# Modulation as per-partition columns, and eight projection tiles mixed into the attention pairs, in a hybrid decoder layer

## The chip, the cores and the metric

One Trainium2 chip, eight cores, one program. Each core takes 256 of the 2048 prompt tokens and one of the eight decode samples. The metric is the device time of the slowest core in microseconds (us); the median of three runs of the kernel before is 411.03.

## The reference

One layer (DEPTH is 1) of a mixer with four branches, in float32, cut to what matters here:

```python
mod = silu(c) @ w_ada + b_ada
shift, scale, gate = split(mod, 3)
h = rmsnorm(x) * norm_g * (1 + scale) + shift
z = h @ w_in                          # 14 parts: pu pg dq dk dv dg ch cb cc cg sq sk sv sg
A = pool_mix(pu)                      # windows 2, 4, 8, 16, then a 64 x 64 map per group
B = dilated_attention(dq, dk, dv)     # 6 heads, dilations 1, 4, 16, mixed by their weights
C = cb * conv3(cc * ch)
D = window_attention(sq, sk, sv)      # 4 heads, 2 key heads, window 128, sinks
y = concat(A*silu(pg), B*silu(dg), C*silu(cg), D*silu(sg))
x = rmsnorm(x + gate * (y @ w_out)) * final_g
```

The same is done for 2048 prompt rows and for eight samples with caches; keys, values and states are outputs too.

## The kernel before

All matrix work keeps float32 accuracy by three products: each operand is split into a high part (ScalarE casts it to float32r) and a low part (the rest, by VectorE, here and there GpSimd), and `three` multiplies hi by hi, hi by lo and lo by hi (L658 to L660). Small products take plain float32, which leaves two records a matmul in the trace.

**Start.** `strips` (L675) forms 512 columns of mod in four 32-row strips, `part` adds them up and `spread` (L684) broadcasts the row to 128 partitions; `scale_chunk` makes the scale rows. x is normalised and scaled by rows (L1241), then turned by eight transpositions (`x_turn`, L704). w_ada comes in twelve halves of 1 MB through two buffers, x in eleven tiles through four.

**Value stage.** For each of eleven x tiles: ScalarE casts h high (`high_part`), VectorE subtracts (`low_part`), TensorE makes the V rows (`values`), ScalarE moves them to v_stage and GpSimd stores them to v_dram. Between tiles stand strips 2 to 5, `sample_row` (L691, the shift row and the samples' scale) and two spreads for the gate.

**Projections.** `project(t)` goes through 26 tiles of 128 output columns in the order of PROJ, each in one to four groups of 260 to 354 tokens, on two alternating banks; a group has 24 matmuls. The weights of a tile arrive in one of two buffers w_raw (SyncE, L514) and are split (L1019, L1275) into a ring of three; a load waits for the split two tiles before. The shift enters as a column of its own (`shift_column`). Convolution, pool sums and the sample's attention (`decode`, ten steps) stand between the last tiles. After dk2, GpSimd loads V back in the layouts of the dilations, and adds vb to all of it (L616).

**Attention.** Units are a head and a half of the tokens; two make a pair, six dilated pairs (1024 logits a row) and four window pairs (448). `slot(j)` on each engine does scores of pair j (L803), turns the probabilities of earlier units (L817), weighs V (L842 to L844 or L834 to L837), turns the result (L857). VectorE makes the logits (L1444) and scales the result (L1462), ScalarE takes exponentials and copies turned probabilities. Through the slots run nine W_out tiles: VectorE multiplies each with the gate (`scale_out`, L1285), both split it; GpSimd forms the sample's output row with it as s_acc (L647 to L653).

**Output.** `last_slots` holds all 36 products of the output (4 banks x 9 tiles, three matmuls each) beside the last attention; `sample_out` (L919) closes the sample's row. VectorE adds x (L1622), ScalarE squares (L1174) and takes the root, VectorE finishes (L1617), SyncE stores.

The order of every engine is written out by hand; semaphores alone join them.

## Time and profile before

| | us |
|---|---|
| median of 3 runs (lowest, highest) | 411.03 (407.69, 412.83) |
| span of the profiled execution, slowest core | 408.5 |
| other cores' spans | 396.2 to 405.5 |
| TensorE busy | 358.5 |
| VectorE, ScalarE, GpSimd busy | 179.8, 141.0, 94.1 |
| span beside the median | 2.5 less |

The profiled execution's own time isn't given with the page, so its span stands for it. Read the stages along TensorE: start to 39, values to 113, projections to 280, attention to about 367, output to 402, the last rows to 408.5.

### The profile page before, as it was taken

The numbers are of one execution on the slowest core, as the hardware profiler recorded it, in microseconds if no ns is written. First come the engines' busy times: TensorE is split into PE (matmuls) and PEld (weight loads), VectorE is DVE, ScalarE is ACT, GpSimd is POOL, SyncE is SP. The second block draws the span as 40 slices with busy tenths as digits, with TensorE's granted clock in tenths as the row PEclk, the third lists the DMA queues.
The fourth block names the chain that finished last, engine by engine and source line by source line (L and its number), as shares of the span: only waits on it lengthen the run. The fifth ranks groups of instructions, "written<-read, shape, count | busy, mean of one in ns | idle before, by whom it ended". The sixth has DMA issues, their size and how long they took to land.

```text
span 408.5 us, 5849 instructions; the slowest of 8 cores (396.2 to 408.5 us)
## 1 busy us (share of the span) xinstructions
PE 358.5 (88%) x2372; PEld 300.4 (74%) x2372; DVE 179.8 (44%) x324; ACT 141.0 (35%) x249; POOL 94.1 (23%) x66
## 2 busy tenths in 40 slices
PE   1156989999999999999896959989999798989993
PEld 0005977577589799999895859779888687877682
DVE  2146543722211414023567535564464667571434
ACT  1226552241220322133331154225457457460132
POOL 0005010010010200070796000100219557760000
PEclk9999999999999999998796989999999689566998
DMA  7994898719820422079326933462011311500002
GB/s 205 263 284 185 247 288 220 246 52 285 327 93 0 126 114 99 5 197 321 110 100 73 171 124 133 77 110 97 2 53 53 104 53 53 207 2 0 0 2 103
DMA packets 18371, 52.91 MB, mean 130 GB/s; under 512 B 2711, under 2 KB 3000, under 8 KB 18214
## 3 DMA queue, kind: packets, MB, share of 16 engines
q1 hardware_dynamic: 15544, 43.88, 36.7%
q0 software_dynamic: 2800, 8.65, 7.8%
q8 instruction: 19, 0.31, 0.4%
q14 instruction: 8, 0.07, 0.0%
HBM read 47.97 MB, written 4.57 MB: 129 GB/s over the span
## 4 chain that ended last, share of the span: by engine, by line
PE 68%; DMA 19%; DVE 8%; issue 2%; ACT 2%; SPq 0%; DVEq 0%; ACTq 0%
PE psum L658 15%; PE psum L659 14%; PE psum L660 14%; DMA ada<-w_ada 8%; DMA w_raw<-w_tiles 6%; PE psum L803 5%; PE psum L842 5%; PE psum L817 4%; DMA g_bc<-norm_g 3%; DMA x_in<-x_rows 2%; PE psum L675 2%; DVE w_lo L1275 1%; PE psum L704 1%; PE psum L691 1%; DVE lg L1444 1%
## 5 line engine op out<-in xcount | busy, mean ns | idle before, releaser
L658 PE MATMUL psum<-h_hi_b,w_hi 128*128 128x260 f32 (+3 forms) x288 | 89.0, 309 | 10.1 <-DVE z_c L1365 4.6
L659 PE MATMUL psum<-h_lo_b,w_hi 128*128 128x260 f32 (+3 forms) x288 | 88.1, 306 | 0.0
L660 PE MATMUL psum<-h_hi_b,w_lo 128*128 128x260 f32 (+3 forms) x288 | 87.8, 305 | 0.0
L658 PEld LDWEIGHTS psum<-h_hi_b,w_hi 128*128 128x128 f32 x288 | 58.1, 202 | 12.3 <-DVE w_lo L1275 6.8
L659 PEld LDWEIGHTS psum<-h_lo_b,w_hi 128*128 128x128 f32 x288 | 58.4, 203 | 0.0
L660 PEld LDWEIGHTS psum<-h_hi_b,w_lo 128*128 128x128 f32 x288 | 58.3, 202 | 0.0
L1275 DVE TENSOR_TENSOR w_lo<-w_raw,w_hi 128x1024 fp32r<-128x1024 f32 x26 | 34.1, 1314 | 49.2 <-ACT w_hi L1019 46.2
L1019 ACT CAST w_hi<-w_raw 128x1024 fp32r<-128x1024 f32 x26 | 27.1, 1047 | 37.5 <-DMA w_raw<-w_tiles 19.6
L650 POOL TENSOR_SCALAR w_raw<-w_raw,y_t 128x1024 f32<-128x1024 f32 x8 | 24.4, 3051 | 30.5 <-DVE wo L1285 30.5
L675 PE MATMUL psum<-ada,c_silu 128*32 128x512 f32 x96 | 15.8, 754 | 11.8 <-DMA ada<-w_ada 11.8
L571 POOL DMA_DIRECT2D v_dram<-v_stage x11 | 6.2, 566 | 76.7 <-ACT v_stage L1029 76.7
L842 PE MATMUL psum<-v,p_t 128*128 128x64 f32 x168 | 21.6, 284 | 2.5 <-DVE o_nat L1462 2.5
L842 PEld LDWEIGHTS psum<-v,p_t 128*128 128x128 f32 x168 | 21.2, 204 | 2.7 <-issue 2.7
L1462 DVE TENSOR_SCALAR o_nat<-psum,stats 128x64 f32<-128x64 f32 x20 | 5.7, 284 | 38.1 <-PE psum L837 22.9
L1118 ACT COPY p_t<-psum 128x1024 f32<-128x1024 f32 x12 | 12.1, 1012 | 26.3 <-PE psum L817 26.3
L984 ACT ACTIVATE gate_bc<-x_in 128x1024 f32<-128x1024 f32 (+1 forms) x11 | 11.6, 1059 | 26.5 <-DMA x_in<-x_rows 26.5
L616 POOL TENSOR_TENSOR v<-v,vb 128x1920 f32<-128x1920 f32 (+2 forms) x3 | 17.3, 5781 | 15.2 <-DMA dec_vn<-v_dram 15.2
L817 PE MATMUL psum<-consts,lg 128*128 128x128 f32 (+1 forms) x128 | 20.3, 302 | 0.0
L658 PE MATMUL psum<-wv_hi,h_hi_b 128*128 128x512 f32 (+1 forms) x48 | 20.1, 419 | 0.0
L1103 ACT ACTIVATE lg<-lg,stats 128x1024 f32<-128x1024 f32 (+1 forms) x20 | 19.0, 951 | 1.7 <-DVE stats L1444 1.7
L653 POOL TENSOR_TENSOR s_acc<-s_acc,w_raw 128x1024 f32<-128x1024 f32 x8 | 18.8, 2356 | 0.7
L659 PE MATMUL psum<-wv_lo,h_hi_b 128*128 128x512 f32 (+1 forms) x48 | 19.0, 395 | 0.0
(237 smaller groups left out, 672.4 us busy)
## 6 DMA issues: line engine op xcount, KB each, us to landing
w_raw<-w_tiles SPq DMA_DIRECT2D x26, 512.0 KB, 4.9
ada<-w_ada SPq DMA_DIRECT2D x12, 1024.0 KB, 10.3
x_in<-x_rows SPq DMA_DIRECT2D x10, 512.0 KB, 8.5
w_raw<-w_out SPq DMA_DIRECT2D x9, 512.0 KB, 3.4
w_raw<-w_v SPq DMA_DIRECT2D x4, 512.0 KB, 11.4
consts<-const SPq DMA_DIRECT2D x1, 1947.0 KB, 14.1
v<-v_dram POOLq DMA_DIRECT2D x4, 384.0 KB, 7.9
v<-v_dram POOLq DMA_DIRECT2D x1, 1536.0 KB, 14.0
```

Of the source, the lines that this page charges most:

```text
L650: nc.gpsimd.tensor_scalar(w_raw[r % 2][:], w_raw[r % 2][:], y, None, ALU.mult).then_inc(ys_weighed, 1)
L653: nc.gpsimd.tensor_tensor(s_acc[:], s_acc[:], w_raw[r % 2][:], ALU.add).then_inc(ys_added, 1)
L658: pe.matmul(out, hi, mhi, start=start, stop=False)
L659: pe.matmul(out, hi, mlo, start=False, stop=False)
L660: return pe.matmul(out, lo, mhi, start=False, stop=stop)
L675: m = pe.matmul(psum[32 * c:32 * c + 32, b, :], c_silu[:, 4 * r + c, :], ada[n % 2][:, c, :], start=(r == 0), stop=(r == 1))
L803: m = pe.matmul(psum[r0:r1, b, at:at + k_.shape[-1]], q_, k_, start=True, stop=True)
L817: m = pe.transpose(psum[0:w, 4 + x // 512, x % 512:x % 512 + P], lg[s % 3][:, x:x + w], ident)
L842: pe.matmul(out, pt[:, P * x:P * x + P], v, start=(x == 0), stop=False)
L1019: nc.scalar.copy(dst, raw).then_inc(raw_hi, 1)
L1103: nc.scalar.activation(lg[s % 3][:, 0:u.width], lg[s % 3][:, 0:u.width], ACT.Exp, scale=-1.0, bias=stats[:, c:c + 1], accum_out=stats[:, c ...
L1275: dve.tensor_tensor(dst, raw, hi.bitcast(F32), ALU.subtract).then_inc(raw_split, 1)
```

## The change

- x is only divided by its root mean square before it is turned. `mod_columns` forms the scale and shift as columns: blocks of w_ada as weights, silu(c) as two moving columns. `full_part` multiplies the turned tile by the scale column, back into x_in, and high and low part read from there. Strips and spreads stay for the gate alone; ada gets four buffers, x five.
- PROJ is put in another order: keys, queries and gates first; pu, ch, cc and cb (8 tiles, from MIX on) are projected group by group in the slots 1 to 5 on bank 7, and with them go convolution and pool sums.
- vb is no longer added to the dilations' V by GpSimd, but to their result by VectorE; the stored V gets it late (`own_values`).
- The sample's output row: `sample_parts` takes W_out blocks as weights and one column of y, VectorE adds; GpSimd's products go.
- The output's products for three banks are spread over the slots 7 to 10 (`out_early`), and `sample_out` moves behind out_part(1, 1, 7).

```diff
--- before.py
+++ after.py
...
-             "dk0 dq0 dk1 dq1 dk2 dq2 sk0 sq0 sq1 pu0 pg0 pu1 pg1 ch0 dg0 ch1 cg0 cc0 cg1 cc1 dg1 dg2 sg0 sg1 cb0 cb1".split())
+             ("dk0 dk1 dk2 sk0 dq0 dq1 dq2 sq0 sq1 dg0 dg1 dg2 sg0 sg1 cg0 cg1 pg0 pg1 "
+             "pu0 pu1 ch0 cc0 ch1 cc1 cb0 cb1").split())
...
+MIX = PROJ.index(("pu", 0))
...
+            return n % 2 if n < first_mixed else 7
...
+        MIXED = {1: ((a_(0),), (b_(0),), (a_(1),)),
+                 2: ((b_(1),), (a_(2),), (b_(2),)),
+                 3: ((a_(3),), (b_(3),), (a_(4),)),
+                 4: ((b_(4),), (a_(5),), (b_(5),)),
+                 5: ((pools[0],), (a_(6),), (pools[1], a_(7)))}
+        assert [n for j in MIXED for part in MIXED[j] for n in part] == list(range(first_mixed, len(groups)))
+        SCALED = {PDIL: (0, 1), PDIL + 1: (2, 3), PDIL + 2: (4,), PDIL + 3: (5, 6), PDIL + 4: (7, 8)}
+        OUT_BANK = {(0, 0): 1, (0, 1): 3, (1, 0): 7, (1, 1): 0}
...
+                if 4 <= n < 8:
+                    sp.wait_ge(mod_mm, n // 2 - 1)
+                elif n in (8, 9):
+                    sp.wait_ge(mod_mm, 4)
+                elif n >= 10:
+                    sp.wait_ge(strip_half, n - 9)
...
+                if i >= 5:
+                    sp.wait_ge(h_ready, i - 4)
...
-            for t, n, c in ((v1[:], 5, slice(0, 384)), (v4[:].rearrange("p e b c -> p (e b) c"), 4, slice(0, 384)),
-                            (v16[:], 8, slice(0, 384)), (svt[:, 0:5, :], 5, slice(384, 512))):
-                nc.gpsimd.tensor_tensor(t, t, vb[:, c].unsqueeze(1).broadcast_to([P, n, c.stop - c.start]), ALU.add).then_inc(
-                    v_shifted, 1)
+            nc.gpsimd.tensor_tensor(svt[:, 0:5, :], svt[:, 0:5, :], vb[:, 384:512].unsqueeze(1).broadcast_to([P, 5, P]),
+                                    ALU.add).then_inc(v_shifted, 1)
...
-            pool.wait_ge(ys_ready, 1)
-            for k in range(Y):
-                r = 4 + NT + k
-                pool.wait_ge(raw_loaded[r % 2], 16 * (r // 2 + 1))
-                y = y_t[:, k, OWN:OWN + 1]
-                if k == 0:
-                    nc.gpsimd.tensor_scalar(s_acc[:], w_raw[r % 2][:], y, None, ALU.mult).then_inc(ys_added, 1)
-                else:
-                    pool.wait_ge(wo_scaled, k + 1)
-                    nc.gpsimd.tensor_scalar(w_raw[r % 2][:], w_raw[r % 2][:], y, None, ALU.mult).then_inc(ys_weighed, 1)
-                    pool.wait_ge(ys_weighed, k)
-                    pool.wait_ge(ys_added, k)
-                    nc.gpsimd.tensor_tensor(s_acc[:], s_acc[:], w_raw[r % 2][:], ALU.add).then_inc(ys_added, 1)
...
+            def mod_columns(m):
+
+                for r in range(2):
+                    ada_ready(pe, 2 * m + r)
+                for c in range(4):
+                    at = 2 * (4 * m + c)
+                    for k in range(KD):
+                        mm = pe.matmul(psum[:, 6, at:at + 2], ada[ADA_BUF[2 * m + k // 4]][:, k % 4, P * c:P * c + P],
+                                       c_silu[:, k, 0:2], start=(k == 0), stop=(k == KD - 1))
+                mm.then_inc(mod_mm, 1)
...
             for i in range(11):
                 values(i)
                 if i + 2 < 11:
                     x_turn(i + 2)
-                if i in (1, 3, 6, 8):
-                    strips({1: 2, 3: 3, 6: 4, 8: 5}[i])
-                if i == 4:
-                    pe.wait_ge(part_ready, 4)
-                    for j in range(4):
-                        sample_row(j, j, 68 if j < 2 else 4)
+                if i in (2, 4):
+                    mod_columns(2 if i == 2 else 3)
+                if i in (6, 8):
+                    strips(4 if i == 6 else 5)
...
+            def out_early(k):
+
+                split_done(pe, RAWS - Y + k)
+                if k == 0:
+                    pe.wait_ge(ot_copied, PDIL - 1)
+                for x, first in enumerate((0, 4, 7, 8)):
+                    if k == first:
+                        pe.wait_ge(y_split, x + 1)
+                for b, n in ((0, 0), (0, 1), (1, 0)):
+                    out_part(b, n, k)
+
+            def sample_parts(j):
+
+                for k in scaled(j):
+                    r = 4 + NT + k
+                    pe.wait_ge(raw_loaded[r % 2], 16 * (r // 2 - 1))
+                    if k == 0:
+                        pe.wait_ge(ys_ready, 1)
+                        pe.wait_ge(pt_copied, NDIL)
+                    elif k == scaled(j)[0]:
+                        pe.wait_ge(ot_copied, j - 1)
+                    for c in range(KD):
+                        at = KD * (k % 2) + c
+                        m = pe.matmul(psum[:, 5, at:at + 1], w_raw[r % 2][:, P * c:P * c + P], y_t[:, k, OWN:OWN + 1],
+                                      start=True, stop=True)
+                    m.then_inc(row_mm, 1)
...
             def slot(j):
+
                 if j == 1:
                     turn_probs(0)
                 scores(j)
+                sample_parts(j - 1)
+                mixed(j, 0)
                 if j > 1:
                     turn_probs(2 * j - 2)
                 weigh(2 * j - 3)
+                mixed(j, 1)
+                if j > PDIL:
+                    out_early({1: 0, 2: 1, 3: 3, 4: 5}[j - PDIL])
                 turn_probs(2 * j - 1)
+                mixed(j, 2)
+                if j > PDIL + 1:
+                    out_early({2: 2, 3: 4, 4: 6}[j - PDIL])
                 weigh(2 * j - 2)
                 turn_out(j - 2)
...
+            for j in range(1, NPAIR + 1):
                 slot(j)
-            last_slots()
+            pe.wait_ge(x_ready, NU)
+            for k in range(4):
+                out_part(1, 1, k)
+            sample_parts(NPAIR)
+            weigh(NU - 1)
+            for k in range(4, 7):
+                out_part(1, 1, k)
+            turn_out(NPAIR - 1)
+            out_early(7)
+            out_part(1, 1, 7)
+            sample_out()
+            out_early(8)
+            out_part(1, 1, 8)
...
+            def scale_columns():
+
+                dve.wait_ge(mod_mm, 2)
+                link(dve.tensor_tensor(s_col[:], pairs(0), both(16), ALU.add))
+                link(dve.scalar_tensor_tensor(s_col[:], s_col[:], 1.0, both(0), ALU.add, ALU.mult))
...
+                if i != SAMPLE_AT:
+                    dve.tensor_tensor(h, x, scale(1, rows), ALU.mult).then_inc(hf_ready, 1)
+                    return
...
+                    dve.scalar_tensor_tensor(dst, src, w, vb[:, 64 * u.head:64 * u.head + 64], ALU.mult, ALU.add).then_inc(
+                        o_copied, 1)
...
+            slot(NPAIR + 1)
+            gated(NPAIR)
+            split_low(3)
             dve.wait_ge(end_loaded, 16 * 3)
             dve.wait_ge(ys_mm, 1)
             for n in range(2):
```

TensorE at its start. Before, strips and spreads of the mod row come first, then two turned x tiles:

```order
L675 MATMUL psum<-ada_69,c_silu 32x512 x4
L675 MATMUL psum<-ada_70,c_silu 32x512 x4
L684 MATMUL psum<-mod,consts 128x512
L675 MATMUL psum<-ada_69,c_silu 32x512 x4
L675 MATMUL psum<-ada_70,c_silu 32x512 x4
L684 MATMUL psum<-mod,consts 128x512
L704 MATMUL psum<-consts,x_in_75 128x128 x8
L704 MATMUL psum<-consts,x_in_76 128x128 x8
L658 MATMUL psum<-wv_hi,h_hi_a 128x384
```

After, the same place, up to the second call of mod_columns:

```order
L782 MATMUL psum<-consts,mod_rows 128x24
L762 MATMUL psum<-consts,x_in_77 128x128 x8
L724 MATMUL psum<-c_silu,ada_69 128x2 x4
L724 MATMUL psum<-c_silu,ada_70 128x2 x4
L724 MATMUL psum<-c_silu,ada_69 128x2 x4
L724 MATMUL psum<-c_silu,ada_70 128x2 x4
L724 MATMUL psum<-c_silu,ada_69 128x2 x4
L724 MATMUL psum<-c_silu,ada_70 128x2 x4
L724 MATMUL psum<-c_silu,ada_69 128x2 x4
L724 MATMUL psum<-c_silu,ada_70 128x2 x4
L762 MATMUL psum<-consts,x_in_78 128x128 x8
L724 MATMUL psum<-c_silu,ada_81 128x2 x4
```

The four strips and two spreads are gone; a turned tile comes first, then blocks of ada as weights, 32 matmuls of two columns a call.

SyncE's queue in the value stage. Before, x tiles (x_in) and ada halves:

```order
L496 DMA ada_69<-w_ada 128x4x512
L496 DMA ada_70<-w_ada 128x4x512
L502 DMA x_in_77<-x_rows 128x1024
L502 DMA x_in_78<-x_rows 128x1024
L496 DMA ada_69<-w_ada 128x4x512
L496 DMA ada_70<-w_ada 128x4x512
L502 DMA x_in_75<-x_rows 128x1024
L502 DMA x_in_76<-x_rows 68x1024
L496 DMA ada_69<-w_ada 128x4x512
L496 DMA ada_70<-w_ada 128x4x512
L502 DMA x_in_77<-x_rows 128x1024
L496 DMA ada_69<-w_ada 128x4x512
```

After, from the load of x 5 on:

```order
L559 DMA x_in_77<-x_rows 128x1024
L552 DMA ada_81<-w_ada 128x4x512
L552 DMA ada_82<-w_ada 128x4x512
L559 DMA x_in_78<-x_rows 128x1024
L559 DMA x_in_79<-x_rows 128x1024
L552 DMA ada_81<-w_ada 128x4x512
L552 DMA ada_82<-w_ada 128x4x512
L559 DMA x_in_80<-x_rows 128x1024
L552 DMA ada_81<-w_ada 128x4x512
L559 DMA x_in_83<-x_rows 68x1024
L552 DMA ada_82<-w_ada 128x4x512
L559 DMA x_in_77<-x_rows 128x1024
```

x 8, 9 and 10 each stand behind an ada half that was given its buffer in the same stage; before, x 8 and 9 stood ahead of the last four halves.

VectorE at the end. Before (r_s is the sample's row, resid the tokens'):

```order
L1606 TENSOR_TENSOR r_s<-psum,gate_s 1x512
L1607 TENSOR_TENSOR r_s<-r_s,x_s 1x512
L1606 TENSOR_TENSOR r_s<-psum,gate_s 1x512
L1607 TENSOR_TENSOR r_s<-r_s,x_s 1x512
L1456 TENSOR_TENSOR stats<-stats 128x1
L1457 RECIPROCAL stats<-stats 128x1
L1462 TENSOR_SCALAR o_nat_119<-psum,stats 128x64
L1474 TENSOR_TENSOR y_t<-psum,gates 128x128
L1611 TENSOR_TENSOR small<-small 1x1
L1523 TENSOR_TENSOR y_lo<-y_t,y_hi 128x256
L1616 RECIPROCAL small<-small 1x1
L1617 SCALAR_TENSOR_TENSOR r_s<-r_s,small,final_g 1x1024
```

After:

```order
L1563 TENSOR_SCALAR o_nat_125<-psum,stats 128x64
L1577 TENSOR_TENSOR y_t<-psum,gates 128x128
L1626 TENSOR_TENSOR y_lo<-y_t,y_hi 128x256
L1741 TENSOR_TENSOR r_s<-psum,gate_s 1x512
L1742 TENSOR_TENSOR r_s<-r_s,x_s 1x512
L1741 TENSOR_TENSOR r_s<-psum,gate_s 1x512
L1742 TENSOR_TENSOR r_s<-r_s,x_s 1x512
L1746 TENSOR_TENSOR small<-small 1x1
L1751 RECIPROCAL small<-small 1x1
L1752 SCALAR_TENSOR_TENSOR r_s<-r_s,small,final_g 1x1024
L1757 TENSOR_TENSOR resid<-psum,x_own 128x512 x2
```

The sample's row has moved behind the last attention result and its low part, directly ahead of the token rows.

## Rows read from the trace of the kernel before

**Rows 1.** The page: engines (busy us, share, instructions) and costliest groups.

```profile
PE 358.5 (88%) x2372; PEld 300.4 (74%) x2372; DVE 179.8 (44%) x324; ACT 141.0 (35%) x249; POOL 94.1 (23%) x66
...
L1275 DVE TENSOR_TENSOR w_lo<-w_raw,w_hi 128x1024 fp32r<-128x1024 f32 x26 | 34.1, 1314 | 49.2 <-ACT w_hi L1019 46.2
L1019 ACT CAST w_hi<-w_raw 128x1024 fp32r<-128x1024 f32 x26 | 27.1, 1047 | 37.5 <-DMA w_raw<-w_tiles 19.6
```

**Rows 2.** Windows: busy us of each engine, granted clock, DMA share, GB/s.

```profile
45.20:113.00 67.80, 66.35 (x367) 48.55 (x366) 26.31 (x31) 23.09 (x39) 5.09 (x9) 1.00 0.76 237
196.00:245.00 49.00, 38.94 (x268) 36.70 (x268) 27.79 (x45) 15.03 (x27) 24.20 (x12) 0.86 0.53 110
280.00:316.00 36.00, 35.92 (x410) 30.64 (x410) 18.55 (x42) 20.93 (x29) 14.01 (x5) 1.00 0.15 45
316.00:329.00 13.00, 10.50 (x82) 8.40 (x82) 8.73 (x14) 4.21 (x6) 6.29 (x4) 0.63 0.27 83
347.00:361.00 14.00, 14.00 (x68) 11.97 (x68) 9.38 (x18) 7.01 (x19) 9.05 (x5) 0.52 0.40 151
361.00:374.00 13.00, 10.62 (x36) 8.43 (x36) 6.42 (x19) 3.76 (x11) 5.62 (x2) 0.61 0.01 1
```

**Rows 3.** TensorE in order of time: start, length; idle time before and its releaser.

```profile
198.75 0.36 PE L658 MATMUL psum<-h_hi_b,w_hi 128*128 128x260 f32 x1 [1.81 <-ACT z_u L1058]
...
218.72 0.59 PE L658 MATMUL psum<-h_hi_b,w_hi 128*128 128x264 f32 x1 [3.61 <-ACT gates L1060]
...
240.40 0.36 PE L658 MATMUL psum<-h_hi_b,w_hi 128*128 128x260 f32 x1 [4.64 <-DVE z_c L1365]
...
271.88 0.70 PE L768 MATMUL psum<-sum_a,pool_w 128*128 128x257 f32 x2 [1.58 <-ACT gates L1060]
...
319.96 3.22 PE L842 MATMUL psum<-v,p_t 128*128 128x64 f32 x14 [2.50 <-DVE o_nat L1462]
...
346.84 0.66 PE L834 MATMUL psum<-svt,p_t 128*128 128x64 f32 x2 [1.28 <-DVE o_nat L1462]
...
363.51 0.41 PE L834 MATMUL psum<-svt,p_t 128*128 128x64 f32 x2 [1.47 <-DVE o_nat L1462]
```

**Rows 4.** L895: weight loads with one moving column; durations ns min/median/max, and in time.

```profile
L895 PEld LDWEIGHTS psum<-consts,dec_o x6: 181/187/187, 272.5 to 273.1; 6*128 6x128 f32 x6
...
272.51 0.74 PEld L895 LDWEIGHTS psum<-consts,dec_o 6*128 6x128 f32 x6 [0.33 <-issue]
```

**Rows 5.** A window of the start, w_raw's landings, two matmuls of a 260-column group.

```profile
14.00:28.00 14.00, 4.04 (x14) 0.84 (x18) 4.66 (x6) 4.82 (x6) 0.00 (x0) 1.00 0.98 308
...
DMA to landing us min/median/max: 3.1/3.8/15.5
...
227.07 0.28 PE L660 MATMUL psum<-h_hi_b,w_lo 128*128 128x260 f32 x1
...
228.98 0.29 PE L658 MATMUL psum<-h_hi_b,w_hi 128*128 128x260 f32 x1
```

**Rows 6.** The start: a pair of strips, and GpSimd's wv_lo, in order of time.

```profile
27.87 1.93 PE L675 MATMUL psum<-ada,c_silu 128*32 128x512 f32 x8 [0.81 <-DMA ada<-w_ada]
...
31.48 5.11 POOL L579 TENSOR_TENSOR wv_lo<-w_raw,wv_hi 128x1024 fp32r<-128x1024 f32 x2 [31.04 <-ACT wv_hi L1019]
```

**Rows 7.** Value stage: a half of strips(2), the sample rows.

```profile
53.40 1.07 PE L675 MATMUL psum<-ada,c_silu 128*32 128x512 f32 x8 [1.05 <-DMA ada<-w_ada]
...
72.29 3.69 PE L691 MATMUL psum<-mod,consts 128*68 128x512 f32 x8
```

**Rows 8.** The tail on VectorE and ScalarE, in order of time.

```profile
385.23 0.68 DVE L1606 TENSOR_TENSOR r_s<-psum,gate_s 1x512 f32<-1x512 f32 x1
...
388.71 1.28 ACT L1179 ACT_TABLE_LOAD   x1
...
401.95 0.69 DVE L1622 TENSOR_TENSOR resid<-psum,x_own 128x512 f32<-128x512 f32 x1 [1.24 <-PE psum L660]
...
404.15 1.28 DVE L1617 SCALAR_TENSOR_TENSOR resid<-resid,small,final_g 128x1024 f32<-128x1024 f32 x1
```

More of the change, by code:

```diff
@@ L190, in build_program @@
         ada = [Plan(ring_at + 8192 * b).put(f"ada{b}", [P, 4, 512]) for b in range(2)]
+        wv_far = [Plan(hb_at + 4096 * b).put(f"wv_far{b}", [P, D]) for b in range(2)]
         st = Plan(rest_at)
@@ L721, in values @@
                 m.then_inc(group_done, 1)
+            pe.wait_ge(const_loaded, 16)
+            pe.wait_ge(cols_loaded, 32)
+            pe.transpose(psum[:, 7, 0:24], mod_rows[:], ident[0:24, 0:24]).then_inc(cols_turned, 1)
+            x_turn(0)
             pe.wait_ge(c_ready, 1)
-            strips(0)
-            pe.wait_ge(const_loaded, 16)
-            spread(0)
-            strips(1)
-            spread(1)
-            x_turn(0)
+            mod_columns(0)
             x_turn(1)
+            mod_columns(1)
             for i in range(11):
@@ L1139, in split_high, with mixed @@
                 nc.scalar.copy(y_hi[:, k, 0:OWN], y_t[:, k, 0:OWN]).then_inc(y_hi_ready, 1)
+            def mixed(j, part):
+                if j in MIXED:
+                    for n in MIXED[j][part]:
+                        t = groups[n][1]
+                        if by_act(n):
+                            evac(n)
+                        if n == of_tile[t][-1] and t + 2 < NT:
+                            raw_high(4 + t + 2)
             def slot(j):
@@ L1165, in _ @@
                     decode(t - FIRST_DEC)
-                if t == EARLY_AT:
-                    slot(0)
-            for j in range(1, NPAIR + 1):
+            for j in range(NPAIR + 1):
                 slot(j)
@@ L1184, in _ @@
             root(0, 1, 44)
-            split_high(3)
             for n in range(2):
@@ L1535, in sample_gates, with add_rows, mixed @@
                 dve.sem_inc(ys_ready, 1)
+            def add_rows(j):
+                for k in scaled(j):
+                    if k == scaled(j)[0]:
+                        dve.wait_ge(row_mm, scaled(j)[-1] + 1)
+                    src, acc = psum[:, 5, KD * (k % 2):KD * (k % 2) + KD], small[:, 0:KD]
+                    if k == 0:
+                        dve.tensor_copy(acc, src).then_inc(row_added, 1)
+                    else:
+                        dve.wait_ge(row_added, k)
+                        dve.tensor_tensor(acc, acc, src, ALU.add).then_inc(row_added, 1)
+            def mixed(j, part):
+                if j in MIXED:
+                    for n in MIXED[j][part]:
+                        name, t = groups[n][0:2]
+                        if name != "pool" and n == of_tile[t][0]:
+                            shift_column(t)
+                        if not by_act(n):
+                            evac(n)
+                        if n == of_tile[t][-1] and t + 2 < NT:
+                            raw_low(4 + t + 2)
             def slot(j):
                 logits(2 * j)
+                mixed(j, 0)
+                if j == 3:
+                    pool_sums(0)
+                add_rows(j - 1)
+                for k in scaled(j - 1):
+                    raw_low(4 + NT + k)
                 logits(2 * j + 1)
                 copy_o(2 * j - 3)
+                if j == PDIL - 1:
+                    short_conv(1)
+                    gate_conv()
+                mixed(j, 1)
+                if j == 3:
+                    pool_sums(1)
+                if j == 4:
+                    pool_sums(2)
+                if j == PDIL + 1:
+                    split_low(0)
+                mixed(j, 2)
                 copy_o(2 * j - 2)
+                if j == PDIL - 2:
+                    short_conv(0)
+                if j == PDIL - 1:
+                    branches_ready()
                 gate_o(j - 2)
-                for k in range(Y):
-                    if scale_slot(k) == j - 2:
-                        raw_low(4 + NT + k)
-                for k in range(Y):
-                    if scale_slot(k) == j:
-                        scale_out(k)
+                for k in scaled(j):
+                    scale_out(k)
                 if j == PDIL + 1:
@@ L1562, in gated @@
                 dve.sem_inc(y_gated, 1)
-            for t in range(NT):
-                if 0 < t < NT - 2:
+            for t in range(MIX):
+                if t:
                     raw_low(4 + t + 2)
```

482 lines of the change are left out of this document (233 added, 249 removed).

## The prediction

> **What bounds the kernel now.** Read the page first: TensorE is busy for 358.5 of 408.5 us, the next engine for less than half of that [rows 1]. So everything is read from TensorE: which stretches are full, which idle, and at what clock. The windows by stage come second [rows 2]: the value stage (45.2 to 113) is full to 66.4 of 67.8 us, while the stretches from 196, 316, 347 and 361 us show a granted clock of 0.86, 0.63, 0.52 and 0.61 of full speed. Third, TensorE's order of time with its idle times [rows 3]: projections stop for 1.81, 3.61, 4.64 and 1.58 us, the attention for 2.50, 1.28 and 1.47 us. Behind each of the longer ones the clock stands at 1.2 instead of 2.4 GHz for some us. That is what mixing can win. Against it stands what the change gives to TensorE.
>
> I count against the profiled execution's span, 408.5 us; its own time isn't shown. The median of the runs is 411.03 us, 2.5 above the span, and I add the same difference to the median.
>
> **The price of the new TensorE work.** Two new forms have a 128 x 128 float32 block as weights and 2 columns (modulation) or 1 (sample row) as moving operand. The nearest in the trace has 128 weight columns and one moving column [rows 4]. Each float32 matmul leaves two records (three matmuls of L895, six records). A single load lasts 0.187 us; six take 0.74, so the pace is (0.74 - 0.187) / 5 = 0.111 us. It has 6 rows where the new forms have 128, but the group with 128 rows and 64 moving columns has nearly the same pace at half clock, doubled: 3.22 / 14 = 0.23 us [rows 3]. So the weight load sets it. One call of mod_columns is 4 x 8 matmuls, 64 records, 7.1 us at full clock and about 13.4 at half (0.21 each). One row of W_out is 8 matmuls, 16 records, 1.78 us; nine are 16.0. Bounds: 0.25 us a record, what a lone record lasts, and half of 0.111 if loads hid behind one another. I take 0.111, from the same 128 columns.
> The Trainium skill (TensorE: Matmul & The Clock Gate, LDWEIGHTS) counts a load by its columns alone, P / 1.2 ns, 107 ns for 128: this trace agrees. The same page's table under Back-to-back issue gap has about 60 cycles for N up to 64, by which a call of mod_columns would take 64 x 0.025 = 1.6 us. By the rows, the load decides.
>
> **Start, until the first value tile is done (45.2 us before).** Transfers no longer wait for buffers. Up to the second ada half 2.7 MB must land; at the 308 GB/s of 14 to 28 us, less at the very start [rows 5], that is at about 12.7 us. There mod_columns(0) starts. TensorE is at half clock in this part: the strips of 27.87 us take 1.93 us [rows 6], the same ones take 1.07 once warm [rows 7], although the strips and the spread next to them had left TensorE only gaps of 0.8 us since 25.1. A stream that moves 2 columns per load will hardly do more. So 12.7 + 13.4, a transposition of 1.6 and 13.4 more: 41.1 us, behind the weights (7.2 MB, some 28 us), which are no longer what is waited for. Then scale columns, full part, high part, low part on VectorE and ScalarE, 4.2 us; and the last quarter of wv_lo stands behind high_part, casts of 1.05 [rows 1] and two GpSimd subtractions, 5.1 together [rows 6], 9.9 us after 41.1. With its six matmuls at half clock (1.9) the tile ends at 53.0: **+7.8**.
>
> **Value stage (67.8 us).** Removed: strips 2 and 3 with their waits, 3.1 and 2.5 us, and the eight records of the sample rows, 3.6 [rows 7]: -9.2. Added: two mod_columns, +14.2. A full stage hides none of it. The clock: from 347 to 361 us TensorE is busy for 14.00 of 14.00 and has loads for 11.97, yet is granted 0.52 [rows 2]; so being busy with short matmuls doesn't hold the clock, and 7 us with next to no moving columns should lose it. I take 31 records at full rate, 33 at half (+3.3) and 2 us in the value tile behind: +5.3 each, +10.6. New waits: x 8 now stands on the SP queue behind two ada loads that need mod_columns(3), and x 9 behind one that needs the first half of strips(4) (the SP rows of the change). From that half, 1.6 MB land after some 7.7 us, and squares, root and scaling, which are of the width of rows 1 with small partners, take 3.1; TensorE has 1 + 5.6 us of work. The wait is 4.3, with 0.3 at x 8 and 2.0 of half clock behind. Sum **+22.2**.
>
> **Projections.** The four stops (11.6 us) and the lower clock behind them (49 x 0.14 = 6.9 from 196 us [rows 2], of which I leave 1.0 to denser reasons: 5.9) go: convolution, pool sums and GpSimd's long additions leave this stage. That is -17.5. What is late next is the weight tile: gates and queries now stand in a row, 14 tiles of 24 matmuls, 0.119 each (16 start in the 1.91 us between the two of rows 5) and 2.9 us, while two raw buffers give one per (3.8 landing [rows 5] + 1.05 and 1.3 splitting [rows 1] + 0.3) / 2 = 3.2 us, worse during the V loads that now fall on them (landing up to 15.5). +3.5 for stops, +1 clock, +2 for more time at the 0.81 clock that dense stretches already show. **-11**.
>
> **Six dilated pairs.** Each turn gets two or three projection groups of 2.9 us, which cover ScalarE's and VectorE's part. The 2.50 us stop and the 13 us window at 0.63 (4.8 us) go: **-7.3**. The groups have one bank, but each turn has 1.0 us or more of other matmuls between two, about what one evacuation takes.
>
> **Four window pairs and output.** Gone: 1.28 + 1.47 of stops and 14 x 0.48 + 13 x 0.39 = 11.8 of half clock: -14.6. Added: 16.0 - 0.9 for sample rows against the old final row product, and 1.5 where out_early(0) waits for copy_o(11) and split_low(0). Clock: 3.6 us blocks of one-column matmuls open three of the turns. Nothing to +42 (all of the some 42 us at half); I take +8, near the share these turns already have. **+10.0**.
>
> **Tail.** Before, the sample row's operations begin at 385.2, 16 us ahead of TensorE's end at 401.7, and the last finish ends at 405.4, 3.7 after it [rows 8]. Now sample_out stands behind out_part(1, 1, 7), 2.8 us before TensorE's end. VectorE then has four operations of 0.68, waits for ScalarE's squares and a table load of 1.28, finishes the row (1.27), and only then takes the first token half (the VectorE rows of the change), 3.8 us after TensorE's end. From there both token blocks take 7.7. 11.6 against 3.7: **+8**.
>
> **Sum:** 7.8 + 22.2 - 11 - 7.3 + 10.0 + 8 = +29.7, so 438.2 of span and 441 for the median.
>
> **Rivals.** (1) The clock holds: TensorE warms up in mod_columns and doesn't lose it. For it: short attention matmuls run at 1.00 from 280 to 316 [rows 2]. Against it: strips, and 347 to 361 us. Then the start ends at about 40.9 (-4.3), the value stage costs +11.6, the last turns +2.0: sum -1.1, 410, no change. The Trainium skill (TensorE: Matmul & The Clock Gate, Part 1) speaks for it in so far as there activity as such releases the clock.
> (2) Faster: loads overlap. If a record with one or two columns costs half, 0.055 us, the 272 records behind the start lose 15 us against (1), and the start is set by transfers (-9.5 instead of -4.3): 390. It decides under about 0.09 us a record with a clock that holds. Against it: that pace, and the 0.23 of the 128 rows at half clock.
> (3) The last four turns stay at half clock throughout (+42 instead of +8): 475.
> (4) The mixing doesn't mix: groups stop on their single bank in each of 15 parts, for 1 us each: 456.
>
> **Chances.** Forecast 0.55, (1) 0.19, (2) 0.14, (3) 0.05, (4) 0.07. The range goes down to between (2) and (1), and up to (4): 402 to 457. A measurement can tell about 2% here. Faster 0.16, same 0.19, slower 0.65.
>
> **What would show it.** mod_columns: 64 records in 13 us at the start, 7 to 11 later; 16 records of L1007 in 1.8. Granted clock at 0.5 behind them. First value tile done at 53, x 9's transposition behind a stop of 4 us. No stop over 2 us in the dilated pairs. VectorE's last sample operation after TensorE's end. I am wrong if mod_columns takes under 4 us, or if the clock stays at 1.00 through it.

## The result, and the profile of the changed kernel

The changed kernel takes **494.69 us** (median of 4 runs, 492.47 to 496.54) against 410.26 us (407.69 to 412.83) of the kernel before, run beside it: a ratio of **1.2035**, interval 1.1953 to 1.2118. The direction was forecast. The size was not: 441 us were forecast, in a range up to 457. Ratios, here and below, are formed from the fast executions alone, those in which no die ran at a lower clock, and can differ a little from the quotient of the medians. The profiled execution has a span of 494.7 us on its slowest core, 86.2 more than before.

Four marks in TensorE's order of time cut both spans into the same five stretches: the end of the first value tile, the end of the last value tile, the first scores of a window pair, TensorE's end. The forecast's terms for projections and for the six dilated pairs are added here, since eight tiles moved from one to the other.

| Stretch | Before, us | After, us | Difference | Forecast |
|---|---|---|---|---|
| start, to the first value tile's end | 45.2 | 55.4 | +10.2 | +7.8 |
| value stage | 73.3 | 118.0 | +44.7 | +22.2 |
| projections and dilated pairs | 216.1 | 219.5 | +3.4 | -18.3 |
| window pairs and output | 67.3 | 87.3 | +20.0 | +10.0 |
| tail, to the span's end | 6.6 | 14.5 | +7.9 | +8.0 |

More than half of the loss is in one stretch, and the last one is as forecast. The table compares the slowest core of each profile. The medians over all eight cores tell the same: 44.2, 71.8, 211.6, 66.6 and 6.6 us before, 55.5, 114.9, 216.0, 87.3 and 14.5 after. The rest is read stretch by stretch.

**The start and the modulation.** TensorE's order of time, the four calls of mod_columns (start and length in us; the time in brackets is the idle time before):

```profile
14.99 13.79 PE L724 MATMUL psum<-c_silu,ada 128*128 128x2 f32 x64 [1.25 <-DMA ada<-w_ada]
...
30.38 13.65 PE L724 MATMUL psum<-c_silu,ada 128*128 128x2 f32 x64
...
66.46 10.19 PE L724 MATMUL psum<-c_silu,ada 128*128 128x2 f32 x64
...
88.50 11.60 PE L724 MATMUL psum<-c_silu,ada 128*128 128x2 f32 x64
```

The same 64 records last 13.79, 13.65, 10.19 and 11.60 us, which is 0.216, 0.213, 0.159 and 0.181 each. The windows show what happens inside the third (busy us of TensorE, of its weight loads, VectorE, ScalarE, GpSimd; then granted clock, DMA share, GB/s):

```profile
28.00:44.00 16.00, 16.00 (x76) 15.95 (x76) 0.00 (x0) 0.00 (x0) 0.00 (x0) 1.00 0.74 241
64.00:68.00 4.00, 4.00 (x34) 3.97 (x32) 3.21 (x4) 1.81 (x5) 0.54 (x1) 1.00 0.20 76
68.00:72.00 4.00, 4.00 (x30) 4.00 (x30) 2.05 (x3) 2.31 (x4) 0.00 (x0) 0.78 0.04 15
72.00:76.00 4.00, 4.00 (x20) 4.00 (x20) 0.00 (x0) 0.00 (x0) 0.00 (x0) 0.50 0.00 0
```

TensorE is busy for all of every window, its loads too, and the clock goes 1.00, 0.78, 0.50: from its 2.4 GHz level to its 1.2 GHz level while a stream of two-column matmuls runs. Look also at the first of these rows: from 28 to 44 us the clock column says 1.00, and yet a record takes 0.21 us, the half-clock pace. The column is made of the entries of the clock that the trace holds, and the first one of this core stands at 53.2 us, where the value matmuls go from 0.52 to 0.34 us each. Ahead of it, 1.00 means that nothing was noted, and the durations tell the clock. (The prediction had read the start in this way, by the strips' 1.93 against 1.07 us.) The Trainium skill (TensorE: Matmul & The Clock Gate, Part 1, "Seeing it yourself") warns that clock events in a trace were seen to be unreliable and should be checked against another measure. Here the durations are that measure, and they show no wrong event but a stretch that has none.

**The value stage.** The two largest idle times of the whole trace stand here, and both have the same releaser:

```profile
107.64 1.03 PE L762 MATMUL psum<-consts,x_in 128*128 128x128 f32 x8
...
117.27 0.79 PE L713 MATMUL psum<-wv_hi,h_hi_b 128*128 128x512 f32 x1 [8.59 <-DVE h_lo_b L1358]
...
124.85 1.03 PE L762 MATMUL psum<-consts,x_in 128*128 128x128 f32 x8
125.81 1.92 PE L738 MATMUL psum<-ada,c_silu 128*32 128x512 f32 x16
...
143.26 0.79 PE L713 MATMUL psum<-wv_hi,h_hi_b 128*128 128x512 f32 x1 [15.52 <-DVE h_lo_b L1358]
```

These are values(6) and values(7). Their x tiles had been transposed long before (107.64 is x 7's). What kept them is seen on ScalarE:

```profile
112.99 1.06 ACT L1071 ACTIVATE gate_bc<-x_in 128x1024 f32<-128x1024 f32 x1 [27.02 <-DMA x_in<-x_rows]
...
114.91 1.05 ACT L1080 CAST h_hi_b<-x_in 128x1024 fp32r<-128x1024 f32 x1
...
139.06 1.06 ACT L1071 ACTIVATE gate_bc<-x_in 68x1024 f32<-68x1024 f32 x1 [23.10 <-DMA x_in<-x_rows]
...
140.90 1.04 ACT L1080 CAST h_hi_b<-x_in 128x1024 fp32r<-128x1024 f32 x1
```

ScalarE idles for 27.02 and 23.10 us in front of square(8) and square(9), each for the landing of its x tile. Behind square(8) in its order stands high_part(6), behind square(9) high_part(7): the casts at 114.91 and 140.90, which values(6) and values(7) need. And the SP queue shows when the tiles were asked for:

```profile
100.13 0.93 SPq L552 DMA_DIRECT2D ada<-w_ada  x2
101.10 0.50 SPq L559 DMA_DIRECT2D x_in<-x_rows  x1
126.94 0.37 SPq L552 DMA_DIRECT2D ada<-w_ada  x1
127.35 0.44 SPq L559 DMA_DIRECT2D x_in<-x_rows  x1
```

x 8 goes out at 101.10, behind two ada halves that wait for mod_columns(3), and x 9 at 127.35, behind one that waits for strips(4). But strips(4) stands behind values(6) on TensorE (125.81 above). So the two waits form one chain and add up: x 8 is late, so values(6) is, so strips(4) is, so x 9 is, so values(7) is. Between them they account for all 24.1 us in which TensorE is idle in this stage; its busy time in it is 93.9 us, at a mean granted clock of 0.78.

**Projections and dilated pairs.** The waits of TensorE for others from 240 to 300.26 us (in total, times, longest):

```profile
PE psum L713 <- ACT gates L1149: 9.4, 2, 6.3
PE psum L713 <- ACT q L1149: 4.1, 1, 4.1
PE psum L949 <- DVE dec_all L1608: 2.1, 1, 2.1
```

These 15.6 us answer to the 11.6 us of stops in [rows 3] that were to go. In the same stretch ScalarE idles before its casts of w_raw for 5.04, 8.43 and 5.15 us until a landing. ScalarE, and then TensorE, at the longest of them:

```profile
259.35 1.04 ACT L1109 CAST w_hi<-w_raw 128x1024 fp32r<-128x1024 f32 x1 [8.43 <-DMA w_raw<-w_tiles]
...
263.47 0.16 ACT L1149 ACTIVATE gates<-psum 128x2 f32<-128x2 f32 x1
```

```profile
263.78 0.56 PE L713 MATMUL psum<-h_hi_b,w_hi 128*128 128x260 f32 x1 [6.35 <-ACT gates L1149]
```

This is the pattern of the value stage once more: behind the cast of a late weight tile, in ScalarE's order, stands the copy out of PSUM that TensorE waits for. The late casts at 240.80, 259.35 and 268.79 us are followed by stops of TensorE of 4.11, 6.35 and 3.04. No run changed this order, so it is read from the trace, not tested.

For the issues of w_raw from 231.6 to 274.3 us the landing takes 3.4 / 8.8 / 18.7 us (minimum, median, maximum), where it was 3.1 / 3.8 / 15.5 over the whole kernel before [rows 5]. GpSimd's loads of V go out from 221.4 to 229.1 us, and the last has landed by 244.2: they lie over the first stop only. The two slowest weight tiles were issued at 246.8 and 250.1 us and took 12.5 and 18.7. By then it was GpSimd's stores of keys and values (issued from 247.7 to 250.3) and a load of 576 KB for decode (254.7) that were under way, and the DMA engines were busy to 0.92 and 0.99 from 252 to 260 and 260 to 270 us while moving 133 and 154 GB/s. The windows:

```profile
173.40:240.00 66.60, 66.60 (x439) 64.19 (x437) 15.34 (x31) 11.79 (x18) 10.93 (x18) 1.00 0.36 112
240.00:300.26 60.26, 44.53 (x289) 39.00 (x289) 20.54 (x43) 24.54 (x45) 6.89 (x8) 0.86 0.62 128
300.26:392.89 92.63, 87.42 (x840) 78.59 (x839) 42.95 (x111) 32.88 (x45) 1.40 (x2) 0.98 0.13 41
392.89:480.20 87.31, 83.68 (x493) 72.33 (x492) 40.94 (x89) 26.58 (x57) 2.53 (x2) 0.78 0.20 66
```

The mixed pairs (third row) do what was forecast: clock 0.98, and behind the first turn no stop above 0.92 us. The first has one of 2.67 us, since scores(0) has nothing beside it any more. Over the two stages TensorE is idle for 20.9 us (15.7 + 5.2) and was for 14.4 (11.8 + 2.6), so waits cost 6.5 more; busy time fell from 201.7 to 198.5.

**Window pairs and output** (fourth row) run at clock 0.78 against 0.82 before, and are 20.0 us longer. What is new at their head, in TensorE's order of time:

```profile
400.84 3.73 PE L1007 MATMUL psum<-y_t,w_raw 128*128 128x1 f32 x32
...
411.64 0.76 PE L713 MATMUL psum<-wo_hi,y_hi 128*128 128x512 f32 x1 [3.14 <-DVE y_lo L1626]
...
418.20 3.73 PE L1007 MATMUL psum<-y_t,w_raw 128*128 128x1 f32 x32
...
446.55 4.61 PE L1007 MATMUL psum<-y_t,w_raw 128*128 128x1 f32 x32 [0.48 <-DVE y_t L1577]
```

Two rows of W_out (32 records) take 3.73 us at 400.84 and at 418.20, 0.117 a record, the full-clock pace; the two at 446.55 take 4.61, a part of them at half clock. By form, the 144 sample records are 17.6 us busy. out_early(0) waits for 3.14 us.

**The tail.** VectorE from the sample row's last addition on:

```profile
479.55 0.68 DVE L1742 TENSOR_TENSOR r_s<-r_s,x_s 1x512 f32<-1x512 f32 x1
481.02 0.15 DVE L1746 TENSOR_TENSOR small<-small 1x1 f32<-1x1 f32 x1 [0.79 <-ACT junk_o L1276]
482.63 0.15 DVE L1751 RECIPROCAL small<-small 1x1 f32<-1x1 f32 x1 [1.46 <-ACT small L1281]
482.81 1.27 DVE L1752 SCALAR_TENSOR_TENSOR r_s<-r_s,small,final_g 1x1024 f32<-1x1024 f32 x1
484.02 1.27 DVE L1757 TENSOR_TENSOR resid<-psum,x_own 128x512 f32<-128x512 f32 x2
...
490.35 1.28 DVE L1752 SCALAR_TENSOR_TENSOR resid<-resid,small,final_g 128x1024 f32<-128x1024 f32 x1
```

TensorE's last matmul ends at 480.19; the first token half follows at 484.02, 3.8 later, and the last finish ends at 491.63, 11.4 behind TensorE's end. Counted in the same way it was 3.5 before (405.43 - 401.91; the prediction had set TensorE's end 0.2 earlier and said 3.7).

### The profile page after: what moved, and what is told of

The parts are those of the page before. It is cut to its first block, busy times and chain, and to the rows that moved or that the text cites. A ratio compares the mean times of both kernels' runs of the same rounds, so it can differ in the third digit from the quotient of the medians.

```text
span 494.7 us, 6502 instructions; the slowest of 8 cores (484.4 to 494.7 us)
## 1 busy us (share of the span) xinstructions
PE 414.2 (84%) x2701; PEld 371.3 (75%) x2701; DVE 169.9 (34%) x345; ACT 142.4 (29%) x243; POOL 33.5 (7%) x47
## 4 chain that ended last, share of the span: by engine, by line
PE 71%; DMA 14%; DVE 7%; ACT 4%; issue 2%; POOL 1%; SPq 1%; DVEq 0%; ACTq 0%
PE psum L713 14%; PE psum L714 13%; PE psum L715 13%; PE psum L724 10%; DMA w_raw<-w_tiles 7%; DMA x_in<-x_rows 5%; PE psum L870 4%; PE psum L1007 3%; PE psum L911 3%; PE psum L884 3%; DMA ada<-w_ada 2%; PE psum L762 2%; DVE w_lo L1380 2%; ACT w_hi L1109 1%; POOL wv_lo L640 1%
## 5 line engine op out<-in xcount | busy, mean ns | idle before, releaser
L714 PE MATMUL psum<-h_lo_b,w_hi 128*128 128x260 f32 (+3 forms) x288 | 87.3, 303 | 0.0
L713 PEld LDWEIGHTS psum<-h_hi_b,w_hi 128*128 128x128 f32 x288 | 57.2, 199 | 20.1 <-issue 14.6
L1380 DVE TENSOR_TENSOR w_lo<-w_raw,w_hi 128x1024 fp32r<-128x1024 f32 x26 | 32.3, 1246 | 74.3 <-ACT w_hi L1109 74.3
L724 PEld LDWEIGHTS psum<-c_silu,ada 128*128 128x128 f32 x256 | 49.3, 302 | 1.6 <-issue 1.6
L724 PE MATMUL psum<-c_silu,ada 128*128 128x2 f32 x256 | 49.2, 329 | 1.3 <-DMA ada<-w_ada 1.3
L713 PE MATMUL psum<-wv_hi,h_hi_b 128*128 128x512 f32 (+1 forms) x48 | 23.0, 480 | 24.1 <-DVE h_lo_b L1358 24.1
L713 PEld LDWEIGHTS psum<-wv_hi,h_hi_b 128*128 128x128 f32 (+1 forms) x48 | 10.4, 216 | 29.3 <-DVE h_lo_b L1358 25.3
L1071 ACT ACTIVATE gate_bc<-x_in 128x1024 f32<-128x1024 f32 (+1 forms) x11 | 11.6, 1055 | 61.6 <-DMA x_in<-x_rows 61.6
L713 PE MATMUL psum<-wo_hi,y_hi 128*128 128x512 f32 x36 | 19.3, 536 | 3.1 <-DVE y_lo L1626 3.1
L714 PE MATMUL psum<-wv_lo,h_hi_b 128*128 128x512 f32 (+1 forms) x48 | 21.3, 444 | 0.0
L715 PE MATMUL psum<-wv_hi,h_lo_b 128*128 128x512 f32 (+1 forms) x48 | 21.2, 442 | 0.0
L1358 DVE TENSOR_TENSOR h_lo_b<-x_in,h_hi_b 128x1024 fp32r<-128x1024 f32 (+1 forms) x6 | 6.9, 1142 | 41.6 <-ACT h_hi_b L1080 41.6
L884 PEld LDWEIGHTS psum<-consts,lg 128*128 128x128 f32 (+1 forms) x128 | 16.4, 155 | 4.5 <-ACT lg L1192 3.2
```

The lines of the kernel that those rows point to most:

```text
L713: pe.matmul(out, hi, mhi, start=start, stop=False)
L714: pe.matmul(out, hi, mlo, start=False, stop=False)
L715: return pe.matmul(out, lo, mhi, start=False, stop=stop)
L724: mm = pe.matmul(psum[:, 6, at:at + 2], ada[ADA_BUF[2 * m + k // 4]][:, k % 4, P * c:P * c + P], c_silu[:, k, 0:2], start=(k == 0), stop=( ...
L884: m = pe.transpose(psum[0:w, 4 + x // 512, x % 512:x % 512 + P], lg[s % 3][:, x:x + w], ident)
L1071: nc.scalar.activation(junk_x[0:rows, :], x_in[i % 5][0:rows, :], ACT.Square, accum_out=small[0:rows, i:i + 1]).then_inc(sumsq, 1)
```

## The experiments

Four kernels, each the changed one with one edit, ran on one chip beside the kernel before (412.94 us there). Ratios are to the kernel before.

**e1_late: the order on the engines, with the loads left where they are.**

```diff
-                if i + 3 < 11:
+                if i + 3 < 8:
                     square(i + 3)
                 if i:
                     evac(i - 1)
+                if 8 <= i + 1 < 11:
+                    square(i + 1)
...
-                if i + 2 < 11:
+                if i + 2 < 8:
                     unit_rows(i + 2)
+                if 8 <= i + 1 < 11:
+                    unit_rows(i + 1)
```

The gate copy, one turn later, is the third part of the edit and is left out of this cut.

> The changed kernel with the work on x 8, 9 and 10 put later on ScalarE and VectorE: square(8), (9), (10) stand behind high_part(7), (8), (9) instead of ahead of high_part(6), (7), (8), and unit_rows the same way; the gate copy of spread(4) goes one turn later with them. The loads on the SP queue stay where they are. Theory A (the two stops of 8.6 and 15.5 us in the value stage are head-of-line: square and unit_rows of a late x tile stand in ScalarE's and VectorE's order ahead of high_part and full_part of tiles that are long there): values(6) starts at about 108.7 without a stop, strips(4) goes out 8 us earlier, and what is left is what the prediction priced, a stop ahead of x_turn(8) of about 2 and one ahead of x_turn(9) of about 8; the value stage is 14 us shorter: 481 us. Rival B (TensorE waits for the transfers themselves, whatever stands in the order): the same 24 us of stops under other names, 494 us, no change.

Measured: 491.33 us, ratio 1.1919 (1.1803 to 1.2036). Its interval overlaps that of the changed kernel, so the whole time decides nothing. Its trace does for the place of the waits. TensorE in order of time:

```profile
114.02 1.97 PE L762 MATMUL psum<-consts,x_in 128*128 128x128 f32 x8 [3.04 <-DVE x_in L1340]
115.92 2.62 PE L738 MATMUL psum<-ada,c_silu 128*32 128x512 f32 x16
...
132.85 1.17 PE L762 MATMUL psum<-consts,x_in 68*128 68x68 f32 x8 [8.54 <-DVE x_in L1340]
...
145.41 1.97 PE L762 MATMUL psum<-consts,x_in 128*128 128x128 f32 x8 [3.04 <-DVE x_in L1340]
```

The stops ahead of value matmuls are gone. What waits is now the transposition of x 8, of x 9 and, as a third, of x 10: 3.04, 8.54 and 3.04 against about 2, about 8 and none. ScalarE's squares of x 8 and x 9 tell them apart:

```profile
111.50 1.06 ACT L1071 ACTIVATE gate_bc<-x_in 128x1024 f32<-128x1024 f32 x1
...
130.35 1.06 ACT L1071 ACTIVATE gate_bc<-x_in 68x1024 f32<-68x1024 f32 x1 [5.41 <-DMA x_in<-x_rows]
```

Only x 9 is waited for as a transfer. x 8 had landed at 110.2 us, and x 10 at 134.7, while their squares run at 111.50 and 142.90 without waiting for a landing; these two stops, 6.1 us together, are the way from the square to the transposition, which the edit itself has put behind `evac`. strips(4) runs 9.9 us earlier (115.92 against 125.81), and the last value tile ends at 163.3 instead of 173.4. So theory A's mechanism holds and rival B, the same 24 us under other names, falls: 14.6 us of stops are left on this core. Over the eight cores the stops above 1.5 us in the value stage sum to 10.8 to 14.6 us, against 18.5 to 24.1 in the three profiles that leave this order alone (the changed kernel, e3_wide, e4_tail). But A gave 14 us and the stage gives 10.1 between the slowest cores, 8.8 between the medians. The rest of the span was lost elsewhere: from the first window scores to TensorE's end this core takes 93.8 us against 87.3, at a granted clock of 0.73 against 0.78, with the same 493 matmul records. Whether that is an effect of the edit is taken up behind the fourth run.

**e2_xfirst: the queue.**

```diff
-                            (ada_load, 8), (ada_load, 9), (x_load, 8), (ada_load, 10), (x_load, 9), (ada_load, 11), (x_load, 10)):
+                            (x_load, 8), (x_load, 9), (x_load, 10), (ada_load, 8), (ada_load, 9), (ada_load, 10), (ada_load, 11)):
```

> The changed kernel with one line changed: on the SP queue x 8, 9 and 10 are issued ahead of ada 8 to 11. Theory A: x 8 to 10 then wait only for the low parts of tiles 3 to 5, land before they are needed, and both stops (8.6 and 15.5 us) go; ada 8 and 9 are still issued right behind mod_columns(3), ada 10 and 11 behind strips(4), some 20 us before the next use: 470 us, the value stage about 88 us instead of 112. Rival B (the queue is only full: the same bytes must land either way): ada 8 is late in place of x 8, strips(4) waits for it by 5 us or more, 485 us or above.

Measured: **472.41 us**, ratio 1.1431 (1.1329 to 1.1533), the one of the four that is clearly below the changed kernel, by some 22 us between the medians and 25 by the ratios. Its SP queue, and TensorE in order of time:

```profile
88.16 0.34 SPq L559 DMA_DIRECT2D x_in<-x_rows  x1
100.70 17.59 SPq L552 DMA_DIRECT2D ada<-w_ada  x4
```

```profile
114.97 1.03 PE L762 MATMUL psum<-consts,x_in 128*128 128x128 f32 x8
115.94 1.92 PE L738 MATMUL psum<-ada,c_silu 128*32 128x512 f32 x16
...
123.47 0.66 PE L762 MATMUL psum<-consts,x_in 68*128 68x68 f32 x8
```

The last x tile is asked for at 88.16 instead of 128.24, and between the first value tile and 216 us TensorE has no idle time over 0.8 us. strips(4) doesn't wait for ada 8 either, so rival B falls. One line of queue order was worth 22 us or more: the two stops were waits behind something else in an order, not a shortage of transfer. By the marks of the table the value stage takes 89.1 us (56.4 to 145.5), 28.9 less than the 118.0 of the changed kernel (the expectation's 112 doesn't go by these marks). Of that, 24.1 are the stops, and 4.8 are busy time: the same 479 matmul records keep TensorE busy for 89.1 us instead of 93.9, at a clock of 0.87 instead of 0.78. The span of the slowest core fell by 24.1 only, since its last stretch took 92.1 us instead of 87.3.

**e3_wide: 32 moving columns instead of 2.**

```diff
-                        mm = pe.matmul(psum[:, 6, at:at + 2], ada[ADA_BUF[2 * m + k // 4]][:, k % 4, P * c:P * c + P],
-                                       c_silu[:, k, 0:2], start=(k == 0), stop=(k == KD - 1))
+                        mm = pe.matmul(psum[:, 6, at:at + 32], ada[ADA_BUF[2 * m + k // 4]][:, k % 4, P * c:P * c + P],
+                                       c_silu[:, k, 0:32], start=(k == 0), stop=(k == KD - 1))
```

The offset of the results (`at`) and VectorE's reading of them are spread to 32 columns with it, and are left out of this cut.

> The changed kernel with the matmuls of mod_columns moving 32 columns instead of 2 (the other 30 are zeros, their results are not read). Theory A (a record's length is that of the weight load, and the clock falls because nothing but loads runs): the record stays at 0.11 us at full clock, and with 16 times the columns the clock falls later or not at all in mod_columns(2) and (3): both take 7 to 8 us instead of 10.1 and 11.6; if the 32 columns also warm it in the start, mod_columns(0) and (1) take 8 to 10 instead of 13.7: 475 to 490 us. Rival B (the columns don't matter, loads alone decide the clock): 494 us within 1%, clock 0.50 through the start as before. Rival C (the columns come on top of the load): records of 0.15 and more, slower than 500.

Measured: 494.88 us, ratio 1.2046 (1.1928 to 1.2163), the same as the changed kernel. The four calls:

```profile
15.79 13.84 PE L724 MATMUL psum<-c_silu,ada 128*128 128x32 f32 x64 [1.51 <-DMA ada<-w_ada]
...
31.18 13.70 PE L724 MATMUL psum<-c_silu,ada 128*128 128x32 f32 x64
...
67.26 9.24 PE L724 MATMUL psum<-c_silu,ada 128*128 128x32 f32 x64
...
87.73 9.23 PE L724 MATMUL psum<-c_silu,ada 128*128 128x32 f32 x64
```

Sixteen times the columns add 0.05 us to the 13.79 and to the 13.65. That settles the price: the load is what a record costs, and rival C falls. The clock doesn't come up in the start either. The two later calls take 9.24 and 9.23 us against 10.19 and 11.60, but the same calls with 2 columns took 10.73 and 9.06 in e1_late, so on one core that is inside what they vary by. Over all eight cores the two together have a median of 18.5 us (17.1 to 20.8), against 21.4 (19.0 to 22.2) in the changed kernel and 21.1 (17.2 to 23.1) over the four profiles with 2 columns. So the clock may fall somewhat later with 32 columns, by 2 to 3 us over the two calls together; one profile doesn't decide it, and it falls in each call on each core. Of A the first half holds (the load sets the record). Rival B's time came out; that loads alone decide the clock isn't shown by it.

**e4_tail: VectorE's order behind the last product.**

```diff
-            add_squares(0, 1, 40, 44)
-            finish(0, 1, 44, r_s[:], r_s[:])
             for n in range(2):
                 token_half(0, n)
+            add_squares(0, 1, 40, 44)
+            finish(0, 1, 44, r_s[:], r_s[:])
```

> The changed kernel with one edit in VectorE's tail: the two token halves of block 0 are added ahead of the sample row's squares and its finish. Theory A (the tail is 11.6 us because VectorE waits for ScalarE's squares and table load of the sample row, idle, before it takes a token half that is long there): the first token half starts at 480.5 instead of 484.0, the tail is 8 us, the kernel 491 us. Rival B (the tail is bound by the last products, out_part(1, 1, 8), and by what comes behind them): no change, 494.7.

Measured: 492.03 us, ratio 1.1948 (1.1869 to 1.2026). 2.7 us are less than the intervals resolve; the trace shows the tail by itself. VectorE:

```profile
477.22 0.68 DVE L1742 TENSOR_TENSOR r_s<-r_s,x_s 1x512 f32<-1x512 f32 x1
477.83 1.27 DVE L1757 TENSOR_TENSOR resid<-psum,x_own 128x512 f32<-128x512 f32 x2
...
485.92 1.28 DVE L1752 SCALAR_TENSOR_TENSOR resid<-resid,small,final_g 128x1024 f32<-128x1024 f32 x1
```

From the sample row's last addition to the end of the last finish it is 10.0 us (477.22 to 487.20), against 12.1 (479.55 to 491.63): 2.1 us, not 3.6 as A had it. From TensorE's end to the span's end all eight cores take 12.4 us, where they took 14.5. The token halves come 3.9 us earlier relative to that addition (0.6 behind it instead of 4.5), but the sample row's finish, 1.27 us, now stands between them and the finish of block 0. So A holds in kind, and most of the tail's growth is not this wait: the order of products, in which block (1, 1) no longer runs behind the others, was not tried.

**What the four show together.** None of them edits anything between the first window scores and TensorE's end. Yet on the slowest core that stretch took 93.8, 92.1, 93.8 and 92.2 us in them and 87.3 in the profile of the changed kernel. The window of e1_late for it:

```profile
381.23:475.00 93.77, 90.13 (x493) 78.77 (x492) 40.94 (x89) 26.58 (x57) 2.53 (x2) 0.73 0.18 61
```

The counts are the same as in the changed kernel's row, VectorE's and ScalarE's busy times too; only TensorE's busy time and the clock differ. But a slowest core is picked for being slow, so all cores have to be read. Over the eight cores of the five profiles the stretch takes 84.3 to 93.8 us, with a median of 88.1; in the changed kernel's own profile it is 87.3 on five cores of eight, and 84.3, the lowest, stands twice in e1_late. TensorE is idle in it for 3.6 us on every one of the 40. So +20.0 us is a typical reading, none of the four edits is shown to have changed the stretch, and the clock alone spreads it over some 9 us, where it was 66.4 to 67.3 us on the eight cores before.

Not tried: a kernel that has the modulation as strips again and everything else of the change; one with the eight tiles outside of the pairs; one without the sample row's products; and one in which GpSimd's loads of V start later. No version was run that beats the kernel before; e2_xfirst is the best one, and is still 14% slower.

## Why the prediction was wrong, by its own steps

**Direction: right.** mod_columns costs 64 records at the pace of a weight load. The 13.4 us at half clock were 13.79 and 13.65, the 7.1 + 3.3 of the value stage 10.19 and 11.60, and e3_wide shows that 2 or 32 columns make no difference to a record's length at half clock. That was the step furthest from a row of the trace. Rivals 1 and 2 fell with it: the clock didn't hold, and no record took 0.055 us. Rival 3 fell: the last turns run at 0.78, not at half clock throughout. Rival 4 fell as well: the groups in the pairs don't stop on their bank.

**Start: +10.2 for +7.8.** mod_columns(0) began at 14.99 rather than 12.7, and the rest came nearly as worked out.

**Value stage: +44.7 for +22.2, the step that failed.** The prediction wrote: "x 8 now stands on the SP queue behind two ada loads that need mod_columns(3), and x 9 behind one that needs the first half of strips(4)", and priced 0.3 and 4.3 us, "the wait is 4.3". The queue was read rightly, and the order on ScalarE was not followed on from it. The wait was priced at the transposition of the late tile, with the value matmuls of an earlier tile running beside the transfer. In fact square(8) stands in ScalarE's order ahead of high_part(6), and square(9) ahead of high_part(7), two tiles earlier, so those value matmuls wait too and cover nothing. For x 9 the terms can be set side by side. From the half of strips(4) that releases the queue (126.94 us) to the landing it is 12.1 us, where 7.7 were forecast; from there to the first value matmul 4.2, where 3.1 were; and TensorE has 0.8 us of work meanwhile, where 6.6 were counted. That makes 15.5 instead of 4.3, and half of the difference is the lost cover. x 8 makes 8.6 instead of 0.3.

e1_late puts the cover back, and x 9's stop is 8.5: 12.6 to the landing, 2.5 behind it, 6.6 of work. So the place of the wait had been right for that order, and its landing term was still 4.9 us too small. e2_xfirst takes away the cause and finds the stage near what the other terms gave. Without its waits the forecast is 22.2 - 6.6 = +15.6; e2_xfirst's stage is 89.1 us against 73.3: +15.8.

**Projections and dilated pairs: +3.4 for -18.3.** This term missed by nearly as much, 21.7 us. Half of the argument was right: the pairs are warm and nearly without stops (one of 2.67 us, where none over 2 was forecast). "The four stops (11.6 us) and the lower clock behind them ... go" was wrong. 15.6 us of stops came in their place, and "+3.5 for stops" was the term that was mis-sized. Added up, the forecast took 10.6 us of waits away (11.6 + 2.5 - 3.5), and 6.5 were added: 17.1 of the 21.7. The busy time was to fall by 7.7 and fell by 3.2. The "+2 for more time at the 0.81 clock" did not come at all: the slowest core before has 25.6 us at that level, and no core of the changed kernel has any.

The prediction named late weight tiles under the V loads (landing up to 15.5 us) and gave them no price of their own. The landings are there, 8.8 us in the median and 18.7 at most, but the V loads lie over the first stop alone; the two tiles that took 12.5 and 18.7 us were issued when the V had landed. Which transfers make them late stays open, as no run moved any.

**Window pairs and output: +20.0 for +10.0.** The sample rows were 17.6 us for 16.0 and the wait 3.1 for 1.5. The miss is the clock. One minus the granted clock, times the length, is an estimate of what half clock costs: some 12 us before (67.3 x 0.18), some 19 after (87.3 x 0.22). The forecast had let 11.8 go and put 8 in their place, out of a range of nothing to 42. How much of it the one-column products bring isn't known, since no run leaves them out.

**Tail: +7.9 for +8**, 11.4 us behind TensorE's end. The range failed for a reason of its own: it was built on rivals for single terms, with 475 us at a chance of 0.05 as the worst, and had none in which three terms miss the same way, as the value stage (22.5), the projections with the pairs (21.7) and the window pairs (10.0) did.

## What to carry to other kernels

When a transfer is moved back in a queue, ask who reads it first on every engine, and then what stands behind that reader in its own program order: an in-order engine turns one late tile into a wait of work that had been ready for two tiles. If something behind that wait also releases the next transfer, the waits add up along a chain; draw the chain before giving a price. And float32 products that move one or two columns cost a full weight load each: 64 records of 0.11 to 0.21 us for 512 columns of the modulation, where two halves of strips, with silu(c) as weights, formed the same columns in 1.07 us each [rows 7] and left the adding and broadcasting to others. So try the small operand on the side of the weights and the large one on the side that moves. Last, before a stretch of two profiles is compared, read it on all cores: the slowest core alone suggested 6 us for an edit, where the eight cores show no such effect.
